# The second layer's input projection as block products by Strassen's scheme

**Profile.** One profiled execution on the slowest core, in us unless ns is written; L12 is line 12 of the kernel. 1 busy time (PEld: TensorE's weight loads), 2 busy tenths in 40 slices (PEclk: granted clock), 3 DMA queues, 4 the chain that ended last, 5 costly groups with the idle time before them and its releaser, 6 DMA issues. The chain is left out here.

```text
span 3646.9 us, 46925 instructions
## 1 busy us (share of the span) xinstructions
PE 3464.7 (95%) x17697; PEld 2160.1 (59%) x17697; DVE 1647.0 (45%) x2850; ACT 1061.5 (29%) x2779; POOL 418.2 (11%) x615
## 2 busy tenths in 40 slices
PE   6999999999979999979996999999999988799998
PEld 3555555555557777755553666665555578666665
DVE  3122222222245555545552444444444347578784
ACT  1121121221135555421112323232331255222231
POOL 0000000000020000000000000000000011444441
PEclk9999999999979999989997999999999988799999
DMA  8521221221254110036324211121111179765652
GB/s 288 172 79 51 81 78 51 81 72 54 75 144 115 27 26 17 11 112 206 115 75 152 62 51 58 46 63 49 52 44 42 53 201 258 191 173 146 172 159 73
DMA packets 350658, 362.18 MB, mean 99 GB/s; under 512 B 130003, under 2 KB 278206, under 8 KB 348286
## 3 DMA queue, kind: packets, MB, share of 16 engines
q1 hardware_dynamic: 300102, 308.00, 28.2%
q10 hardware_dynamic: 43496, 28.07, 2.8%
q0 software_dynamic: 6864, 23.47, 2.2%
HBM read 231.45 MB, written 128.01 MB: 99 GB/s over the span
## 5 line engine op out<-in xcount | busy, mean ns | idle before, releaser
L2018 PE MATMUL d_bank<-d_hT,k_big 128*128 128x384 f32 (+2 forms) x1280 | 466.3, 520 | 1.7 <-ACT d_hT L2079 1.7
L568 PE MATMUL a_bank<-k_big,a_hT 128*128 128x512 f32 x1024 | 444.9, 592 | 0.0
L2018 PEld LDWEIGHTS d_bank<-d_hT,k_big 128*128 128x128 f32 x1280 | 242.6, 191 | 201.9 <-issue 101.3
L568 PEld LDWEIGHTS a_bank<-k_big,a_hT 128*128 128x128 f32 x1024 | 192.1, 190 | 229.7 <-issue 229.6
L2158 DVE SCALAR_TENSOR_TENSOR d_cv<-d_xb,k_wconv,d_cv 128x384 f32<-128x384 f32 (+2 forms) x360 | 237.3, 659 | 12.7
L2027 PE MATMUL d_bank<-d_w_in,d_hT 128*128 128x344 f32 (+3 forms) x864 | 239.4, 439 | 0.0
L1092 PE MATMUL c_ps<-k_big,c_q 96*128 96x512 f32 (+3 forms) x576 | 236.1, 540 | 0.0
L2848 PE MATMUL r_bank<-k_w_next,r_mixT 128*128 128x512 f32 x512 | 234.7, 607 | 0.0
L2018 PE MATMUL d_bank<-d_hT,d_w_in 128*128 128x384 f32 (+2 forms) x640 | 233.8, 518 | 0.0
L1545 PE MATMUL m_bank<-m_w_out,m_mixT 128*128 128x512 f32 x512 | 223.6, 595 | 0.0
L2156 DVE TENSOR_SCALAR d_cv<-d_xb,k_wconv 128x384 f32<-128x384 f32 (+2 forms) x120 | 53.6, 446 | 367.9 <-ACT d_xb L2090 288.5
(11 more groups left out here) (385 smaller groups left out, 5011.7 us busy)
## 6 DMA issues: line engine op xcount, KB each, us to landing
k_n_kv<-scratch_qkv SPq DMA_DIRECT2D x17, 1024.0 KB, 5.1
a_w_ada<-in_c_w_ada SPq DMA_DIRECT2D x16, 768.0 KB
scratch_qkv<-d_ts SPq DMA_DIRECT2D x64, 192.0 KB, 2.0
l_kT<-scratch_g_kT SPq DMA_DIRECT2D x17, 512.0 KB, 5.3
l_qT<-scratch_g_qT SPq DMA_DIRECT2D x17, 512.0 KB, 5.9
k_n_kT<-scratch_g_kT SPq DMA_DIRECT2D x17, 512.0 KB, 6.0
r_qT<-scratch_g_qT SPq DMA_DIRECT2D x17, 512.0 KB, 7.4
k_big<-in_a_w_ada SPq DMA_DIRECT2D x2, 4096.0 KB, 20.8
```

The costliest lines, as they stand in the source:

```text
L568: mm = nc.tensor.matmul(o[:n, 0:w], hT[u][:, k, :n], weights[:, k, at:at + w], start=(k == 0), stop=(k == KD - 1))
L2018: mm = nc.tensor.matmul(o[:, 0:w.cols], weights(k, w.a * P, (w.a + 1) * P), hT[w.r % 2][:, k, 0:w.cols], start=(k == 0), stop=(k == KD - 1))
```

**Timings so far.**

| what | value |
|---|---|
| time, median of 3 executions | 3651.63 us (3648.27 to 3652.84) |
| span of the profiled execution | 3646.9 us |
| TensorE busy, whole span | 3464.7 us (95%) |
| VectorE / ScalarE / GpSimd busy, whole span | 1647.0 (45%) / 1061.5 (29%) / 418.2 (11%) us |
| first instruction of TensorE in `project_c`, first block's product, last instruction | 1953.50, 1974.62, 2932.26 us from the start |
| first matmul of the phase after it | 2944.48 us |

**Computes.**

```python
D_MODEL, SEQ, DEC_SEQ, CONV_W = 1024, 2048, 64, 4
G_CONV_CH = 3072                                   # q, k, v: 8 heads x 128 each
IN_C_SIZES = (3072, 8, 8, 1024)                    # qkv, a, b, z: 4112 columns

def gdn_mixer(h, conv_past, S0, w_in, w_conv, a_log, dt_bias, g_out, w_out):
    qkv, a, bb, z = split_cols(h @ w_in, IN_C_SIZES)
    xp = jnp.concatenate([conv_past.astype(dt), qkv], axis=1)
    conv = w_conv[0] * xp[:, 0:t]
    for j in range(1, CONV_W):
        conv = conv + w_conv[j] * xp[:, j:j + t]
    q, k, v = split_cols(jax.nn.silu(conv), (1024, 1024, 1024))
    ...
    o = rmsnorm(o, g_out) * jax.nn.silu(z)
    return (o @ w_out, xp[:, t:], S1)

# and before it, for each layer
#   h = rmsnorm(x, g) * (1 + scale(c)) + shift(c)
```

**Modification.**

`project_c` is rewritten. The rows of the weight (model dimension 0 to 511 and 512 to 1023) and its columns (two channel blocks of a pair) make 2x2 blocks A11, A12, A21, A22, and the tokens of a round are split into a first and a second half, whose slices of the model dimension make `H[0..3]`. Seven products of half size with sums and differences of these blocks take the place of eight; the scheme is Winograd's form of Strassen's. The sums of the tokens' blocks (`H[4]` to `H[6]`, and `H[3]` in place) are made once for a round by VectorE and GpSimd; those of the weights once for a pair, by GpSimd. The products share PSUM banks (P2 is added onto P1, P7 and P4 onto P6, P3 onto P5), and between them ScalarE, VectorE and GpSimd copy and add what has been reached so far.

There are 12 pairs and three rounds: 36 units `conv`, of 288 columns in the first round (two tiles and half of the sample) and 384 in the others, each with 7 x 4 products of the source. The gate follows after all of them, in 16 units of two tiles and 4 x 260 columns; the sample's gate is computed without the scheme. All tokens stay on chip. The weights come by pairs into two slots; those of pairs 0 and 1 are loaded and summed in the phase before (`mlstm`), where 2 MB are loaded now and 8 MB were before. The scratch tensor of the gate is 16 columns wider and has `a` and `b` in it.

```diff
+WINOGRAD = ("P1", "P6", "P5", "P2", "P7", "P3", "P4")
+H_OF = {"P1": 0, "P2": 1, "P3": 2, "P7": 3, "P5": 4, "P6": 5, "P4": 6}
+def quarters(raw, h):
+    return raw[:, 0:4, 0:h], raw[:, 4:8, 0:h], raw[:, 0:4, h:2 * h], raw[:, 4:8, h:2 * h]
+def weight_sums(on, eng, raw, sums, h, made, base):
+    a11, a12, a21, a22 = quarters(raw, h)
+    on.tensor_tensor(sums[:, 0], a21, a22, ALU.add).then_inc(made, 1)
+    on.tensor_tensor(sums[:, 2], a11, a21, ALU.subtract).then_inc(made, 1)
+    eng.wait_ge(made, base + 1)
+    on.tensor_tensor(sums[:, 1], sums[:, 0], a11, ALU.subtract).then_inc(made, 1)
+    eng.wait_ge(made, base + 3)
+    on.tensor_tensor(sums[:, 3], a12, sums[:, 1], ALU.subtract).then_inc(made, 1)
+def weight_of(name, raw, sums, h):
+    a11, a12, _, a22 = quarters(raw, h)
+    return {"P1": a11, "P2": a12, "P3": sums[:, 3], "P4": a22, "P5": sums[:, 0], "P6": sums[:, 1], "P7": sums[:, 2]}[name]
...
-        ROUNDS = [[0, 1, 2], [3, 4, 5], [6, 7, 8], [9, 10, 11, TS], [12, 13, 14, 15]]
+        ROUNDS = [([0, 1], [2, 3], True), ([4, 5, 6], [7, 8, 9], False), ([10, 11, 12], [13, 14, 15], False)]
...
+        for p, r in [(0, 0), (1, 0), (0, 1), (1, 1), (0, 2), (1, 2)] + [(p, r) for p in range(2, PAIRS) for r in range(3)]:
...
+        for p in range(2, PAIRS):
+            loads_at.setdefault(last_of[p - 2] + 1, []).append(p)
+            sums_at.setdefault(min(last_of[p - 2] + 2, first_of[p] - 1), []).append(p)
+        for g in range(N):
...
+            work.append(("seg", g, "P1"))
+            if g >= 1 and g != SWITCH:
+                work.append(("seg", g - 1, "P4"))
...
+            if 1 <= g <= N_CONV:
+                work.append(("taps", g - 1, 0))
...
+            work += [("turn", v) for v in older[0:2]]
+            work += [("seg", g, "P6")] + more.get((g, "P6"), [])
+            if 1 <= g <= N_CONV:
+                work.append(("taps", g - 1, 1))
...
+            work.append(("seg", g, "P5"))
+            work += [("turn", v) for v in older[2:4]]
+            work += [("seg", g, "P2")] + more.get((g, "P2"), [])
+            if 1 <= g <= N_CONV:
+                work.append(("tanh", g - 1))
+            work.append(("seg", g, "P7"))
+            if 1 <= g <= N_CONV:
+                work.append(("silu", g - 1))
+            work += [("seg", g, "P3")] + more.get((g, "P3"), [])
+            work += [("wload", p) for p in loads_at.get(g, [])]
...
         @block.sync
+                elif it[0] == "wload":
+                    p = it[1]
+                    sp.wait_ge(p_done["P4"], last_of[p - 2] + 1)
+                    sp.dma_start(pair_slot(K, p % 2)[0], io["c_w_in"][:, p * 2 * P:(p + 1) * 2 * P].rearrange(
+                        "(k p) n -> p k n", p=P)).then_inc(w_in[p % 2], 16)
...
         @block.gpsimd
+                    nc.gpsimd.tensor_tensor(H[3][:, :, c], H[2][:, :, c], H[3][:, :, c], ALU.subtract).then_inc(t_pool, 1)
...
+                    nc.gpsimd.tensor_tensor(H[6][:, :, c], H[1][:, :, c], H[5][:, :, c], ALU.subtract).then_inc(t_pool, 1)
...
+                elif it[0] == "seg" and it[2] == "P7":
+                    u = units[it[1]]
+                    pool.wait_ge(u3_out, u.g + 1)
+                    pool.wait_ge(s5_out, u.g + 1)
+                    for src, dst in places(u, "C22"):
+                        ins = nc.gpsimd.tensor_tensor(dst, dst, s5[:, src], ALU.add)
+                    ins.then_inc(c22_out, 1)
...
         @block.tensor
+            def ready(u, name):
...
+                if name == "P1" and u.g >= 2:
+                    pe.wait_ge(c21_out, u.g - 1)
+                elif name == "P6":
+                    if u.g >= 2:
+                        pe.wait_ge(c12_out, u.g - 1)
...
+                elif name == "P5" and u.g >= 1:
+                    pe.wait_ge(c11_out, u.g)
+                elif name == "P2":
+                    pe.wait_ge(v1_out, u.g + 1)
+                elif name == "P7":
+                    pe.wait_ge(u2_out, u.g + 1)
+                elif name == "P3":
+                    pe.wait_ge(s5_out, u.g + 1)
+                elif name == "P4":
+                    pe.wait_ge(u3_out, u.g + 1)
...
-                    for k in range(KD):
-                        mm = nc.tensor.matmul(o[:, 0:w.cols], weights(k, w.a * P, (w.a + 1) * P), hT[w.r % 2][:, k, 0:w.cols],
-                                              start=(k == 0), stop=(k == KD - 1))
+                    for k in range(4):
+                        begin, end, adds = name in opens and k == 0, k == 3, name not in opens
+                        if u.kind == "conv":
+                            w = weight_of(name, *pair_slot(K, u.a % 2), P)
+                            mm = nc.tensor.matmul(o[:, 0:u.n], w[:, k, :], h[:, k, offs[u.r]:offs[u.r] + u.n], start=begin, stop=end,
+                                                  skip_group_check=adds)
+                        else:
+                            w = weight_of(name, z_raw[u.a], z_sums, ZC)
+                            mm = nc.tensor.matmul(o[:, 0:ZC], h[:, k, u.at:u.at + P], w[:, k, :], start=begin, stop=end,
+                                                  skip_group_check=adds)
...
         @block.vector
+                    if name == "P6":
+                        dve.wait_ge(p_done["P6"], u.g + 1)
+                        dve.wait_ge(v1_out, u.g + 1)
+                        room(dve, u)
+                        for src, dst in places(u, "C12"):
+                            ins = nc.vector.tensor_tensor(dst, o[:, src], v1[:, src], ALU.add)
+                        ins.then_inc(u2_out, 1)
+                    elif name == "P7":
+                        dve.wait_ge(p_done["P7"], u.g + 1)
+                        for src, dst in places(u, "C22"):
+                            ins = nc.vector.tensor_tensor(dst, o[:, src], v1[:, src], ALU.add)
+                        ins.then_inc(u3_out, 1)
...
```

More of the change, by code:

```diff
@@ L352, with pair_slot @@
 BIG = 16384
-W_EARLY = 4 * 512
-def w_early(K):
-    return [K["big"][:, j * KD * 512:(j + 1) * KD * 512].rearrange("p (k n) -> p k n", n=512) for j in range(W_EARLY // 512)]
+SLOT = 4160
+H_AT = 2 * SLOT
+ZC = 260
+WINOGRAD = ("P1", "P6", "P5", "P2", "P7", "P3", "P4")
+H_OF = {"P1": 0, "P2": 1, "P3": 2, "P7": 3, "P5": 4, "P6": 5, "P4": 6}
+def pair_slot(K, s):
+    raw = K["big"][:, s * SLOT:s * SLOT + 2048].rearrange("p (k n) -> p k n", n=2 * P)
+    sums = K["big"][:, s * SLOT + 2048:s * SLOT + 4096].rearrange("p (j k n) -> p j k n", k=4, n=P)
+    return raw, sums
+def quarters(raw, h):
[11 more added lines that the diff above has]
+    return {"P1": a11, "P2": a12, "P3": sums[:, 3], "P4": a22, "P5": sums[:, 0], "P6": sums[:, 1], "P7": sums[:, 2]}[name]
 def load_qkv(sp, sc, K, t, got):
@@ L1483, in _ @@
                 nc.gpsimd.tensor_tensor(ms[:n, 8:12], ms[:n, 4:8], K["expo"][:n, 0:MH], ALU.pow).then_inc(h_rstd, 1)
+                if t == 8:
+                    pool.wait_ge(next_w_in, 32)
+                    for s in range(2):
+                        weight_sums(nc.gpsimd, pool, *pair_slot(K, s), P, next_w_summed, 4 * s)
+            pool.wait_ge(next_w_summed, 8)
         @block.tensor
@@ L1802, in project_c @@
[L1802 to L1810, removed]
@@ L1854, in project_c @@
[L1854 to L1880, removed]
@@ L1881, in project_c @@
[L1881 to L1906, removed]
@@ L1908, in project_c @@
-        wide = [w for w in turns if w.a < 2 * GH]
-        tokens = [w for w in turns if w.a >= GH]
-        for k, w in enumerate(tokens):
-            w.v = k
-        for w in wide:
-            w.stored = sum(y.dmas for y in wide if y.k % 2 == w.k % 2 and y.k <= w.k)
-        rounds_x = {r: sum(len(ROUNDS[y]) for y in range(r + 1)) for r in range(len(ROUNDS))}
-        block = ctx.enter_context(nc.Block())
-        def load_x(eng, k):
-            t, u = xtiles[k], k % AHEAD
-            eng.dma_start(x[u][:rows(t), :], sc["x1"][t * P:t * P + rows(t), :]).then_inc((x_in if k < AHEAD else x_late)[u], 16)
@@ new lines, in project_c @@
+        tailT, tail_out, tail_stored, ab_out, z_tanh, z_made, zs_done, zs_tanh, zs_made = (
+            sem(n) for n in ("tailT", "tail_out", "tail_stored", "ab_out", "z_tanh", "z_made", "zs_done", "zs_tanh", "zs_made"))
+        x_in = [sem(f"x_in{u}") for u in range(2)]
+        w_in = [sem(f"w_in{u}") for u in range(2)]
+        z_in = [sem(f"z_in{f}") for f in range(2)]
+        w_summed, z_summed = sem("w_summed"), sem("z_summed")
+        turned, ts_made, squared = ([sem(f"{n}{u}") for u in range(2)] for n in ("turned", "ts_made", "squared"))
@@ new lines, in project_c, with __init__ @@
+        st_s, st_t, st_z = ([sem(f"{n}{u}") for u in range(2)] for n in ("st_s", "st_t", "st_z"))
+        st_zs = sem("st_zs")
+        ident = K["consts"][:, 0, :]
+        class Unit:
+            def __init__(self, kind, a, r, g):
+                self.kind, self.a, self.r, self.g = kind, a, r, g
```

(230 more changed lines are left out.)

616 lines of the change are left out of this document (342 added, 274 removed).

**Predicted.** The prediction took TensorE to set this phase's time: 116 us saved on products, less 38 us given back, leaves a 78 us gain and 3,574 us, with a range of 3,548 to 3,612 us.

**After the run.** Faster: a run takes 2.4% less time than it did.

| kernel | median | range |
|---|---|---|
| before, executions beside the changed kernel | 3649.95 us | 3647.78 to 3652.84 (4) |
| changed | 3561.26 us | 3558.83 to 3563.29 (4) |

The ratio is 0.9762 (95% interval 0.9748 to 0.9776), so the changed kernel is 2.4% faster. The medians are 88.7 us apart, and the spans of the profiled executions (3646.9 and 3557.2 us) 89.7 us.

What follows compares the result with a forecast made beforehand.

Steps and rivals of the forecast that it cites:

- an eighth of TensorE's columns: In TensorE's block and gate products, seven for eight save 87 us and 29 us, together 116 us.
- What is given back: Costs of the new order in this phase, from its start to small waits at segment ends: together 38 us.
- Five tiles before the first product: At the phase's start, the first product waits for five tiles in place of three and for token sums: 8 us.
- ScalarE crowded in the first four units: In the first four units, three tiles each are normalised and transposed, which crowds ScalarE: 8 us.
- token sums: Sums of the tokens' blocks for rounds two and three cost 6 us.
- The stall at pair 2: Pair 2's weights are asked for only near the end of the unit before: one stall of about 8 us.
- Last unit and small waits: A longer last gate unit and small waits at segment ends: 8 us.
- The strongest way to the other side: Each of 52 units waits 2.5 us for additions, returning 130 us: about 3,704 us; slower by over 0.2% had chance 0.04.

**Why the prediction was right, and where its terms were not.**

**The main cause: an eighth of TensorE's columns is gone.** With the scheme taken out of the changed kernel, its sums and additions with it, and the rewritten order kept, it took 3662.32 us, 0.5% more than the kernel before beside it (3645.17); so the scheme's seven products for eight are the whole gain, and the rewritten order by itself costs some 17 us. The clearest pair is that kernel with eight products and the kernel with seven whose load of weights comes in time (3553.02 us), for neither waits for the load of pair 2, the third pair of weight blocks: 961.67 and 849.22 us of TensorE busy, 112.5 us apart, and 109.3 us apart in time. Worked out from columns: a unit of blocks loses eight instructions of 288 or 384 columns, a unit of the gate eight of 260, in sum 12 x 8 x 288 + 24 x 8 x 384 + 16 x 8 x 260 = 134,656 columns; eight instructions of 384 columns follow each other in 2.58 us, 0.840 ns a column; that makes 113.1 us. The prediction said 116, from a mean of busy groups in which the ends of matmuls count too (0.86 ns); the step held, and its size was 3 us too large.

The Trainium skill's page "TensorE: Matmul & The Clock Gate", section "Wait — 56ns, not 53.3ns?", puts the starts of matmuls in a row, at the upper clock, at the columns over 2.4 GHz and about 2.5 ns more; for 384 columns that would be an estimated 162.5 ns. The 322.5 ns of one instruction here agree with that only if an instruction of a float32 product passes its columns twice (2 x 160 + 2.5); no run here shows the two passes apart.

**What is given back** was forecast as 38 us and was about 27: the profiled execution is 89.7 us faster, 3.6 of them in the phases ahead and behind, so 86.1 of the 113.1 us stay in this phase. The terms were worse than their sum: some 7 us that nobody had forecast made up for a part of what other terms were too large by, and that is luck:

- *Five tiles before the first product: 8 us forecast, nothing measured.* From the end of the phase before to the first product it is 36.85 us with three tiles and 37.23 with five. The estimate took the three tiles' time for the price of tiles; 5.91 us of it was ScalarE's queue in one of the loads of weights, with ScalarE idle for 4.99 us, and those loads are now gone from there. This is the step that failed. Tiles do have a price: from the first tile's squares to the first product it is 19.03 us with three (1955.59 to 1974.62), the 4.99 us among them, and 20.29 us with five (1953.10 to 1973.39). So by an estimate from these two traces two tiles more cost some 6 us, and the stall that is gone paid for most of it. No run puts the loads back to show it apart.
- *ScalarE crowded in the first four units, 8 us, and token sums, 6 us.* TensorE waited 5.0 us for normalised tiles and 5.0 us for evacuated tokens (transposed ones, copied out of PSUM by ScalarE) ahead of rounds two and three. ScalarE was crowded there, as forecast: it was busy for 7.38 of the 7.67 us from 2005.00 to 2012.67 and for 6.92 of the 7.26 from 2053.31 to 2060.57, in which these waits lie. The sums had no part in that: with all sums of blocks left out the kernel took 3561.09 us, as long as with them (3561.26; 0.9766 and 0.9762 of the kernel before beside each), and the stretch from the first product to TensorE's last instruction had 17.9 us of idle in place of 17.8.
- *The stall at pair 2: 8 us forecast, 8.35 measured* in that stretch by the kernel whose load goes ahead of the stores: of 7.3 us of wait 0.87 are left, and two more are the slow matmuls of the restart behind it. The reason given held: the load was issued late, at 2099.31 us, some 14 us after its slot was free.
- *Last unit and small waits: 8 us forecast.* The way out, from TensorE's last instruction here to the next phase's first matmul, is 2 us longer, and no segment's end shows as a wait.
- *Not forecast:* slow matmuls after a wait. The restart at pair 2 costs 2.1 us of busy time (eight matmuls of 288 columns took 4.00 us in place of 1.94); and with eight products the same stretch has 3.8 us more of busy time than before the change (961.67 against 957.88) for the same columns, in 592 more instructions. The restarts ahead of rounds two and three are a part of that; the rest of it was not taken apart.

**The strongest way to the other side**, products that don't overlap with the additions between them (3,704 us), didn't come about: of 17.8 us of idle time in 869.4 none is put down to an addition or a copy between products. The reason given held: VectorE had 455.9 us of work in that stretch, in a pair's three units 31.16 us of 50.80 (2208.06 to 2258.86 us; forecast were some 12 of 18.5 in one unit), and a product mostly needs what is two segments old (a segment is one of a unit's seven products). How near that limit is was not tried.

So the gain was forecast as 78 us, and the profiled execution has 89.7 (the medians 3,574 forecast and 3561.26 measured). Of the 12 us between them the start makes about 8 and the tokens, sums and segment ends 10 (22 forecast, 10.0 of waits and 2 on the way out measured), the other phases 3.6, which lie within what these phases vary by from one trace to the next; 3 go off because the gain of the columns was smaller, and some 7 for the slow restarts and small remainders.

**What to carry to other kernels.**

Where TensorE is busy without a break and the other engines half of the time, taking columns from it pays at its pace, even if the saving costs the others many additions: work them out per unit, and see that what a product waits for is a segment or two old. Before a start is priced by the time that it took so far, look for what else stood in that time, as an engine's queue issuing loads. Put the loads that a product waits for ahead of the stores in a queue that takes them in order, for a wait on TensorE costs itself and the slow restart behind it.

**What the runs showed of the hardware.**

**The clock after a wait.** In the changed kernel, windows around the wait for pair 2 show the granted clock (the figure ahead of the last two in each row):

```profile
2066.00:2098.00 32.00, 32.00 (x101) 18.81 (x99) 23.18 (x27) 5.61 (x9) 8.95 (x8) 1.00 0.09 25
2098.00:2105.00 7.00, 0.46 (x2) 0.00 (x0) 1.34 (x2) 0.00 (x0) 0.06 (x1) 0.73 0.86 261
2105.00:2111.00 6.00, 5.24 (x10) 3.53 (x11) 0.00 (x0) 0.41 (x1) 5.13 (x6) 0.50 0.00 2
2111.00:2140.00 29.00, 29.00 (x103) 19.36 (x102) 18.83 (x31) 5.20 (x10) 4.54 (x9) 0.99 0.22 64
```

After 7.3 us without work the clock was at the lower of its two levels (0.50, that is 1.2 of 2.4 GHz), and eight matmuls of 288 columns took 4.00 us to the next one's start (2105.76 to 2109.76) in place of 1.94 (2098.13 to 2100.07 in the kernel without the wait). The waits of 2.6 and 2.3 us ahead of rounds two and three, each the second of two in a row, had the like behind them: eight matmuls of 384 columns took 4.2 us to the next one's start, in place of 2.58. The windows of these eight have a granted clock of 0.62 and 0.63, so most of them ran at the lower level:

```profile
2012.67:2016.91 4.24, 4.24 (x9) 2.38 (x9) 3.39 (x2) 0.00 (x0) 2.53 (x1) 0.62 0.02 4
2060.57:2064.76 4.19, 4.18 (x9) 2.40 (x10) 3.40 (x2) 0.00 (x0) 2.47 (x1) 0.63 0.00 0
```

**GpSimd beside VectorE.** The second token sum on VectorE runs at the same time as the first on GpSimd. That one took 5.01 us and the next of the same shape 3.44, by GpSimd's timeline. The rows of VectorE behind it are that second sum and the convolution's first taps, which start while GpSimd makes its second sum:

```profile
2014.38 5.01 POOL L2135 TENSOR_TENSOR d_H<-d_H 128x1536 f32<-128x1536 f32 x1 [6.71 <-DVE d_H L2456]
2019.35 3.44 POOL L2137 TENSOR_TENSOR d_H<-d_H 128x1536 f32<-128x1536 f32 x1
```

```profile
2014.34 1.76 DVE L2458 TENSOR_TENSOR d_H<-d_H 128x1536 f32<-128x1536 f32 x1
...
2019.88 3.67 DVE L2424 TENSOR_SCALAR k_big<-d_xb,k_wconv 128x579 f32<-128x579 f32 x2 [0.30 <-DVE d_xb L2483]
```

The difference of 1.57 us is near VectorE's 1.76. It goes the other way too: the two taps took 3.67 us, and the first of them, begun at 2019.88, ended only at 2023.12, 0.3 us behind the end of GpSimd's second sum (2022.79). In the kernel without sums, where GpSimd does nothing at that time, the same two took 0.95 us:

```profile
2020.04 0.95 DVE L2394 TENSOR_SCALAR k_big<-d_xb,k_wconv 128x579 f32<-128x579 f32 x2 [0.30 <-DVE d_xb L2450]
```

The Trainium skill's page "SBUF — State Buffer", section "SBUF: two separate sides", has the two engines take a pair of ports by an exclusive lock for a whole instruction, a VectorE operation with two SBUF inputs among them where GpSimd's reads SBUF; GpSimd's 5.01 us beside VectorE's sum agree with that. That ports are the reason was not tested apart. It cost the kernel no time that could be measured: without the sums it took 3561.09 us, with them 3561.26.
